# Attention value products in two halves per pair of heads instead of four quarters

## The edit

Value products of a pair are issued only in iterations in which the part number is odd, two parts at a time; in the others only scores and transposes are issued. The waits that stood ahead of part 0 for the first pair (`q_done[1]`, `evac.done(True)`), and those inside `values` at part 0, move with it by one iteration. Nothing else is changed: the same instructions in the same number, the same buffers.

```
-                    if late and p == 0 and part == 0:
+                    if late and p == 0 and part == 1:
                         pe.wait_ge(*self.q_done[1])
-                    if evac and p == 0 and part == 0:
+                    if evac and p == 0 and part == 1:
                         pe.wait_ge(*evac.done(True))
-                    if p >= 0:
+                    if p >= 0 and part % 2:
+                        values(p, part - 1)
                         values(p, part)
```

## The computation

```
def blocked_dense_attention(q, k, v, scale):          # heads A and C
    s = einsum('bqhgd,bkhd->bhgqk', q_blk, k) * scale
    p = softmax(s, axis=-1)
    return einsum('bhgqk,bkhd->bqhgd', p, v)
def window_attention_with_sink(...):                  # heads B: |k - q| <= 128, a sink column in the softmax
def neighbourhood_attention(...):                     # heads D: a window with a bias per head
def memory_cross_attention(h, m, ...):                # 256 memory tokens as keys, softmax(q k) v
def mixer_ab(...): return concatenate([oa, ob]) @ w_out     # 8 heads A, 8 heads B, head size 64
def mixer_cd(...): return concatenate([oc, od]) @ w_out     # 8 heads C, 8 heads D
```

## Where the time went without the edit

| what | value |
|---|---|
| median of 3 runs | 2838.75 us (2838.4 to 2839.07) |
| span of the profiled execution, first to last instruction | 2837.6 us |
| PE busy over the span | 98% |
| DVE, ACT busy over the span | 58%, 23% |
| heads A and B, loop on PE | 99.9 to 188.7 us |
| heads C and D, loop on PE | 878.1 to 990.6 us |
| three cross attentions, start of the loop on PE | 290.6, 1092.6, 2338.3 us |

### Its profile

One profiled execution on the slowest core, in us unless ns is written; L12 is line 12 of the kernel. 1 busy time (PEld: TensorE's weight loads), 2 busy tenths in 40 slices (PEclk: granted clock), 3 DMA queues, 4 the chain that ended last, 5 costly groups with the idle time before them and its releaser, 6 DMA issues.

```text
span 2837.6 us, 38443 instructions
## 1 busy us (share of the span) xinstructions
PE 2794.2 (98%) x15742; PEld 2040.7 (72%) x15742; DVE 1645.4 (58%) x3365; ACT 651.2 (23%) x1349; POOL 5.0 (0%) x22
## 2 busy tenths in 40 slices
PE   8999999999999999999999999999999999999998
PEld 3557588888644486788887557777776775688887
DVE  5685544453344874656744866766656533666654
ACT  5651310000134613201101022522221112222200
POOL 0000000000000000000000000000000000000000
PEclk9999999999999999999999999999999999999999
DMA  4013122222221132222222122211113321222222
GB/s 150 30 45 112 52 82 90 89 97 95 90 74 49 36 117 75 82 83 89 90 89 97 61 68 75 97 54 47 46 54 125 119 101 43 79 90 89 85 94 82
DMA packets 63535, 228.59 MB, mean 81 GB/s; under 512 B 7168, under 2 KB 9472, under 8 KB 62592
## 3 DMA queue, kind: packets, MB, share of 16 engines
q1 hardware_dynamic: 63360, 226.14, 23.4%
HBM read 221.91 MB, written 4.19 MB: 80 GB/s over the span
## 4 chain that ended last, share of the span: by engine, by line
PE 93%; DVE 5%; issue 1%; ACT 0%; DMA 0%; SPq 0%; DVEq 0%; ACTq 0%
PE ps L1982 30%; PE ps L708 17%; PE ps L1377 9%; PE ps L2018 8%; PE ps L1389 5%; PE ps L1458 4%; PE ps L1764 3%; PE ps L1737 2%; PE ps L1420 2%; PE ps L1749 2%; PE ps L740 1%; PE ps L2566 1%; PE ps L2587 1%; PE ps L2792 1%; PE ps L3481 1%
## 5 line engine op out<-in xcount | busy, mean ns | idle before, releaser
L1982 PE MATMUL ps<-h,ring 128*128 128x256 f32 x1136 | 269.0, 380 | 3.8 <-ACT q_p L2116 2.0
L1982 PEld LDWEIGHTS ps<-h,ring 128*128 128x128 f32 x1136 | 214.9, 190 | 37.8 <-issue 8.7
L1982 PE MATMUL ps<-h_sums,w_sums 128*128 128x256 f32 x1008 | 224.4, 379 | 0.0
L1982 PEld LDWEIGHTS ps<-h_sums,w_sums 128*128 128x128 f32 x1008 | 191.5, 190 | 26.0
L708 PE MATMUL ps<-hid_sums,d_sums 128*128 128x256 f32 x676 | 160.7, 379 | 0.5 <-DVE hid_sums L1941 0.5
L708 PEld LDWEIGHTS ps<-hid_sums,d_sums 128*128 128x128 f32 x676 | 128.4, 190 | 18.3 <-issue 0.8
L1923 DVE TENSOR_TENSOR d_sums<-ring 128x512 f32<-128x512 f32 (+1 forms) x47 | 30.9, 657 | 165.3 <-DMA ring<-stream_dram 128.0
L1458 PE MATMUL ps<-o_x,ring 128*128 128x512 f32 x256 | 112.2, 593 | 0.0
L1982 PE MATMUL ps<-c_h_sums,c_sums 128*128 128x256 f32 x504 | 112.2, 379 | 0.0
L1749 PEld LDWEIGHTS ps<-constants,probs 128*128 128x128 f32 x560 | 62.4, 141 | 63.1 <-DVE probs L1871 47.5
L1982 PEld LDWEIGHTS ps<-c_h_sums,c_sums 128*128 128x128 f32 x504 | 95.8, 190 | 13.0
(11 more groups left out here) (713 smaller groups left out, 5197.3 us busy)
## 6 DMA issues: line engine op xcount, KB each, us to landing
ring<-stream_dram SPq DMA_DIRECT2D x395, 512.0 KB, 3.6
bias<-bias_dram SPq DMA_DIRECT2D x8, 448.0 KB, 4.5
mem<-mem_dram SPq DMA_DIRECT2D x3, 1024.0 KB, 6.2
x_kept_dram<-x SPq DMA_DIRECT2D x1, 2048.0 KB, 9.9
x<-x_kept_dram SPq DMA_DIRECT2D x1, 2048.0 KB, 7.8
out_dram<-x SPq DMA_DIRECT2D x16, 128.0 KB, 1.9
x<-x_dram SPq DMA_DIRECT2D x3, 512.0 KB, 7.7
rope_ab<-ropes_dram SPq DMA_DIRECT2D x4, 256.0 KB, 8.1
```

The lines of the kernel that those rows point to most:

```text
L1982: mm = pe.matmul(ps[:, bank + at, 0:256], w(k), x(k), start=start and k == 0, stop=k == 3, skip_group_check=not start)
```

## Timing with the edit

The edit hardly moved the run time (+0.18%).

The changed kernel takes 2843.81 us (median of 21 runs, 2843.08 to 2844.7), the kernel before 2838.81 in the same rounds: a ratio of 1.0018, 95% interval 1.0012 to 1.0023. So it is slower by 5.0 us, just under the 0.2% (5.7 us) that the prediction set as the border, but clear of no difference; 2843.9 was forecast. One run of the kernel before took 3649.03 us, for which the record shows no cause; the others lie between 2838.17 and 2840.22 us.

The account below looks back on a forecast made before the run. PE, busy for 98% of the span, was taken as the bound, with DVE close behind. Heads A +1.8, B +1.4, C -0.3, D +2.4 and cross attentions -0.2 gave +5.1 us: 2843.9 us, 8-in-10 range 2841 to 2847.

Parts of the forecast that it names:

- The chain in the short gap: Between scores and the previous unit's transposes without value products: 3.71 us in A against 3.14 of PE work; 4.54 in D.
- The joint: Two value product parts in a row save 0.15 us; 28 such places in the loops with pairs of heads, 4.2 us.
- Region by region: Sum over attention loops: A +1.8, B +1.4, C -0.3, D +2.4, cross attentions -0.2, in all +5.1 us.
- the first pairs with parts: First pairs of iterations issuing value products: +0.15 us in A (between 0 and 0.4), a gain of about 0.2 in C.
- the tails: Ends of the loops, after B and D: waits of 0.26 and 0.38 us go, totals -0.6 and -0.7.
- The third cross attention: Two output copy waits of 0.39 us go, four short gaps cost 0.1 to 0.4 each; net -0.2.
- the cover is enough: Rival, gap without a part: PE work there hides the chain, only savings count; 2833.1 us, chance 0.05.
- the joint saves nothing: Rival, mid-loop: two parts together save nothing because each part's weights have their own waits; +4.2, 2848.1 us, chance 0.1.
- the x8 rows: Profile rows of two value product parts together: about 1.94 us busy forecast; 2.1 or longer would refute the prediction.
- B and D lose nothing: Rival, heads B and D: already slowed by DVE, a later PE costs nothing further; 2838.8 us, chance 0.12.
- the clock: Rival, TensorE: longer waits lower its clock, costing tens of us in all (over 2860); chance 0.01.
- The border: Whole kernel: a change under 0.2% (5.7 us) can't be told from none; 0.47 of the forecast's 0.72 given to no difference.

Follow-up runs that it names:

- The longer chain: One maximum over 512 scores taken once more per unit of heads A and C: 2853.06 us in the changed kernel, 2845.11 in the kernel before.
- the part on each side: Changed kernel with one value product part ahead of the transposes and one behind, still in every second iteration: 2837.24 us, ratio 0.9993.
- the signal per head: Scaling and transpose copies signalled for each head of a pair: 2834.54 us from the kernel before, 2835.01 us from the changed kernel.
- halves: Value product parts issued two at a time in every second iteration, as in the changed kernel: 2843.81 us.
- quarters: Value product parts issued one in each iteration, as in the kernel before the change: 2838.81 us.

## Looking back

### Why the prediction was right

**The chain in the short gap.** Right, in place and size: 3.71 forecast and 3.71 measured in A, 4.54 in D. The longer chain, the part on each side, and the signal per head moved the gap or covered it as it says. The idle in brackets was 0.50, where the prediction's list had "about 0.6", and in D 1.33 for "about 1.4"; that list had forgotten the overlap of 0.07. What binds in the gap is the part of the chain that lies in DVE's order, the maximum and then the scaling; the exponential had ended before.

**The joint.** Right: 1.94 busy for two parts, so 0.86 for the second. In C it saves more than the 0.15 per joint, since it also takes one block of 128x64 tiles from between blocks of 128x128. The sum of 4.2 us for 28 joints did not hold that: over the program PE is busy 5.0 us less.

**Region by region.** Forecast and measured: A +1.7 and +1.66; B +2.0 and +1.95; C with the start of D -0.1 and -0.06; D +3.15 and +3.18; the first pairs with parts +0.15 and +0.15 in A, -0.2 and -0.33 in C; the tails -0.6 and -0.64, -0.7 and -0.80; the third cross attention -0.2 and -0.14; the first two 0, and the stretch from the end of the first loop to the start of the second 688.54 us before and 688.55 after. The measured parts add up to 4.97; the medians differ by 5.0, and the spans by 4.8, since the first loop starts 0.13 earlier in the trace after the change. The prediction added 1.15 to the span; run by run the time of the changed kernel is 1.28 to 1.36 above its span, which would have moved the forecast by 0.1 to 0.2.

**The third cross attention.** Here the number was right by luck. The prediction took each wait for the output copy at the 0.39 of its bracket, 0.78 for both; but a pair with such a wait took 4.51 where one without takes 3.88, so each cost 0.63, and both 1.26. The four short gaps cost 0.12, 0.45, 0.11 and 0.45, 1.13 in all. With 0.78 against its own 0.1 to 0.4 for each gap, the prediction's terms come to anything from -0.4 to +0.8, with +0.2 in the middle; the -0.2 that it put down isn't worked out from them. Its range of -0.8 to +0.6 holds the measured -0.14.

**The rivals.** That the cover is enough is excluded by the waits; that the joint saves nothing by the x8 rows; that B and D lose nothing by 40.47 and 48.00; the clock by 1.00 in every window. The Trainium skill's rule that a change of tiling mode drains the array ("TensorEngine Tiling (Array Packing)", "Tiling Modes") fits these runs as far as a joint goes (0.86 for 1.01), and PE is busy for 5.0 us less. The rule says that a switch costs, but nothing of the wait that the moved part had been covering.

**The border.** The prediction held that a change under 0.2% can't be told from none in this kernel. With 21 runs of each it could: the interval of 1.0012 to 1.0023 leaves out 1.

**What stays open.** DVE could have scaled a unit before it reduced the next one: the exponential had ended at 124.02, and DVE stood idle for 0.37 before the next scores let it start at 124.54. No run puts the scaling ahead of the maximum, so what that order would give in halves or in quarters isn't shown.

### What to carry to other kernels

Work that fills PE's queue between a producer and its consumer is cover as well as cost: before gathering it to save switches, find the shortest gap that the new order leaves and compare it with the chain through the other engines, which can often be read in the same trace where the loop starts up without that work. An engine's busy share doesn't tell this: after the change DVE is busy for 20.25 of 26.39 us in heads A (77%) and in each pair of iterations idles 0.37 us for PE's scores, while PE idles 0.50 us for DVE's scaling. Nor does the idle in a bracket tell what a wait costs: 0.39 stood there for waits that cost 0.63. Where such a chain binds, a signal for each half of the work, or an order in which side work stands behind what others wait for, gave a gain here (4.5 and 2.0 us, each with the quarters left as they were), where gathering the parts gave a loss.

### What the runs showed of the hardware

A block of two 128x64 value products (four matmul rows of 512 columns) costs 1.01 us after another kind of block and 0.86 after its own. In the third cross attention, where scores, transposes and value products all use 128x128 tiles, nothing is saved: a block of the same four rows takes 0.86 alone and two together 1.72 (2348.70 to 2350.42 in the trace after). In heads C, where the blocks on either side both use tiles of 128 rows by 128, halves have two changes of tile shape in a pair of iterations where quarters have four, and save 7.59 - 7.25 = 0.34 us; in heads A they have five for six, and save the 0.15. The separate signal of each half cost nothing that the rows show: two scalings take 0.88 before and after.
